# Two fused transformer blocks on eight cores: the first loads, the start of the value products and the norm sums are rearranged

### What does this kernel compute?

```python
def rmsnorm(x, g):
    y = x * lax.rsqrt(jnp.mean(x * x, axis=-1, keepdims=True) + EPS)
    return y * g

def first_block(x, mem, ...):                 # x: 1 x 1024 x 1024, fp32
    h = rmsnorm(x, norm_g)
    proj = h @ w_in                           # sb_v, sb_k, sb_q are 512 columns of it each
    y_sb = stick_breaking_attention(heads(sb_q), heads(sb_k), heads(sb_v)) * silu(sb_gate)
    ...                                       # a pooling mixer and a memory attention beside it
    return x + concat([y_pool, y_sb, y_mem]) @ w_out

def reference(...):
    x = first_block(x, mem, ...)
    return second_block(x, ...)               # a short convolution layer, then windowed attention
```

### What does the change do?

The loads of the first stage: value weights of one chunk come in two transfers (one pair of heads, then the other three) where there were four; the first chunk's weights are issued by ScalarE instead of SyncE; tokens of the first chunk come as two pieces of 384 columns, those of chunks 1 to 3 as 768 columns, and the last 256 columns of chunks 0 to 3 as one transfer after chunk 4. These columns are cast, squared and reduced by steps of their own (`rest_hi`, `rest_lo`). VectorE, not ScalarE, casts the first chunk's weights. TensorE runs 12 products of a tile of zeros from the start and 4 more once the first tokens have landed. The norm sums `xnorm0`, `xnorm1` are made after the first key product instead of before it, from an fp32r high and low half of `acc`, and some PSUM banks change places.

```diff
+WAKE = (12, 4)
+FIRST_COLS = 768
+HEAD = FIRST_COLS // 2
...
-USES += [("vtok", 6), ("v6", 7), ("v7", 6), ("xnorm0", 0), ("xnorm1", 1), ("k00", 2), ("k01", 3), ("q0", 4)]
+USES += [("vtok", 6), ("v6", 7), ("v7", 6), ("k00", 0), ("xnorm0", 2), ("xnorm1", 3), ("k01", 1), ("q0", 4)]
...
+        idle = at("idle", 147, [P], F32)
+        acc_hi, acc_lo = at("acc_hi", 139, [S], F32R), at("acc_lo", 203, [S], F32R)
+        xsr = at("xsr", 139, [4, S - FIRST_COLS], F32)
...
+        def value_weights(eng, done, a, z):
+
+            cols = slice(P * a, P * z)
+            eng.dma_start(values[2][:, 0, a:z, :].rearrange("p k m -> p (k m)"), wall[B_V[0]][:, cols])\
+                .then_inc(sig(done), 16)
+            eng.dma_start(values[2][:, 1:PAIRS, a:z, :].rearrange("p n k m -> p n (k m)"),
+                          wall[B_V[1]:B_V[-1] + 1:B_V[2] - B_V[1], :, cols].rearrange("n p d -> p n d"))\
+                .then_inc(sig(done), 16)
...
+            tokens("x_first0", 0, slice(0, HEAD))
             sy.dma_start(vec[:, :], vecs).then_inc(sig("vec_in"), 16)
-
-            tokens(0, slice(0, HALF))
-            first_weights(0)
-            tokens(0, slice(HALF, S))
-            first_weights(1)
-            tokens(1)
-            value_weights(1)
-            tokens(2)
-            tokens(3)
-            value_weights(2)
-            tokens(4)
-            tokens(5)
-            value_weights(3)
-            tokens(6)
-            tokens(7)
+            tokens("x_first1", 0, slice(HEAD, FIRST_COLS))
+            value_weights(sy, "v_first1", 1, 2)
+            tokens("x_in1", 1, slice(0, FIRST_COLS))
+            value_weights(sy, "v_in1", 2, 4)
+            tokens("x_in2", 2, slice(0, FIRST_COLS))
+            tokens("x_in3", 3, slice(0, FIRST_COLS))
+            value_weights(sy, "v_in2", 4, 6)
+            tokens("x_in4", 4, slice(0, S))
+            sy.dma_start(xin[:, 0:4, FIRST_COLS:], xT[:, 0:4, FIRST_COLS:]).then_inc(sig("x_rest"), 16)
+            tokens("x_in5", 5, slice(0, S))
+            value_weights(sy, "v_in3", 6, KC)
+            tokens("x_in6", 6, slice(0, S))
+            tokens("x_in7", 7, slice(0, S))
...
+            def rest_hi():
+                sc.wait_ge(sig("x_rest"), 16)
+                for k in range(4):
+                    sc.activation(xh[:, k, FIRST_COLS:], xin[:, k, FIRST_COLS:], ACT.Copy,
+                                  scale=vec[:, V_G1 + k:V_G1 + k + 1]).then_inc(sig("rest_hi"), 1)
+                sc.activation(xsr[:, :, :], xin[:, 0:4, FIRST_COLS:], ACT.Square).then_inc(sig("rest_square"), 1)
...
+            value_weights(sc, "v_first0", 0, 1)
             sc.preload_act_table_set("natural_log_exp_and_others")
             sc.wait_ge(sig("vec_in"), 16)
             first_tokens_hi(0)
-            first_weights_hi(0)
             first_tokens_hi(1)
             first_weights_hi(1)
...
                 tokens_square(k)
+                if k == 4:
+                    rest_hi()
...
             for j in range(6):
                 values_out(j)
+            sc.activation(acc_hi[:, :], acc[:, :], ACT.Copy).then_inc(sig("acc_hi"), 1)
             values_hi(0)
...
+            copy_hi(B_K[1])
             token_norm(0)
             token_norm(1)
-            copy_hi(B_K[1])
...
+            def first_weights_hi():
+
+                ve.wait_ge(sig("v_first0"), 32)
+                ve.tensor_copy(values[0][:, :, 0, :], values[2][:, :, 0, :]).then_inc(sig("wv_first"), 1)
...
+            def rest_lo():
+
+                for k in range(4):
+                    ve.wait_ge(sig("rest_hi"), k + 1)
+                    tokens_lo(k, slice(FIRST_COLS, S), done="rest_lo")
+                ve.wait_ge(sig("rest_square"), 1)
+                ve.tensor_reduce(acc[:, FIRST_COLS:], xsr[:, :, :].rearrange("p k t -> p t k"), AX, ALU.add)\
+                    .then_inc(sig("rest_sum"), 1)
...
+            ve.memset(idle[:, :], 0.0).then_inc(sig("idle_zero"), 1)
+            first_weights_hi()
             ve.wait_ge(sig("vec_in"), 16)
-            tokens_lo(0, slice(0, HALF), 1)
+            tokens_lo(0, slice(0, HEAD), 1)
             first_weights_lo(0)
-            tokens_lo(0, slice(HALF, S), 2)
+            tokens_lo(0, slice(HEAD, FIRST_COLS), 2)
             first_weights_lo(1)
             for k in range(1, KC):
-                tokens_lo(k)
+                tokens_lo(k, slice(0, FIRST_COLS if k < 4 else S))
+                if k == 4:
+                    rest_lo()
                 tokens_sum(k)
...
+            ve.wait_ge(sig("acc_hi"), 1)
+            ve.tensor_tensor(acc_lo[:, :], acc[:, :], acc_hi.bitcast(F32)[:, :], ALU.subtract).then_inc(sig("acc_lo"), 1)
             values_step(0)
...
+            pe.wait_ge(sig("idle_zero"), 1)
+            for n in WAKE:
+                for _ in range(n):
+                    pe.matmul(bank("vtok", slice(0, P)), idle[:, :], idle[:, :], start=True, stop=True)
+                pe.wait_ge(sig("x_first0"), 16)
...
+            pe.wait_ge(sig("rest_hi"), 4)
+            pe.wait_ge(sig("rest_lo"), 4)
             for j in (6, 7):
...
+            keys(0, 0)
+            pe.wait_ge(sig("acc_lo"), 1)
             for a in range(2):
-                both(f"xnorm{a}", ones, acc[:, HALF * a:HALF * a + HALF], HALF)
-            keys(0, 0)
+                cols = slice(HALF * a, HALF * a + HALF)
+                open_bank(f"xnorm{a}")
+                pe.matmul(bank(f"xnorm{a}"), behind[:, 0, :], acc_hi[:, cols], start=True, stop=False)
+                filled(pe.matmul(bank(f"xnorm{a}"), behind[:, 0, :], acc_lo[:, cols], start=False, stop=True), f"xnorm{a}")
             keys(0, 1)
```

More of the change, by code:

```diff
@@ L392, in pair, with tokens @@
                         .then_inc(sig(f"pair_in{s}"), 16)
-            def tokens(k, part=slice(0, S)):
-                done = "x_rest" if part.start else f"x_in{k}"
+            def tokens(done, k, part):
                 sy.dma_start(xin[:, k, part], xT[:, k, part]).then_inc(sig(done), 16)
[L398 to L407, removed]
             def values_back(n):
@@ L762, in value_weights_hi @@
                 ks = slice(2 * q, 2 * q + 2)
-                sc.wait_ge(sig(f"v_in{q}"), 16 * PAIRS)
+                sc.wait_ge(sig(f"v_in{q}"), 32)
                 sc.activation(values[0][:, :, ks, :], values[2][:, :, ks, :], ACT.Copy).then_inc(sig("wv_hi"), 1)
             def first_weights_hi(k):
-                sc.wait_ge(sig(f"v_first{k}"), 16 * PAIRS)
+                sc.wait_ge(sig(f"v_first{k}"), 32)
                 sc.activation(values[0][:, :, k, :], values[2][:, :, k, :], ACT.Copy).then_inc(sig("wv_hi"), 1)
             def first_tokens_hi(a):
-                part = slice(HALF * a, HALF * a + HALF)
-                sc.wait_ge(sig("x_rest" if a else "x_in0"), 16)
+                part = slice(HEAD * a, HEAD * a + HEAD)
+                sc.wait_ge(sig(f"x_first{a}"), 16)
                 sc.activation(xh[:, 0, part], xin[:, 0, part], ACT.Copy, scale=vec[:, V_G1:V_G1 + 1]).then_inc(sig("xh_hi"), 1)
@@ L777, in tokens_hi @@
                 sc.wait_ge(sig(f"x_in{k}"), 16)
-                sc.activation(xh[:, k, :], xin[:, k, :], ACT.Copy, scale=vec[:, V_G1 + k:V_G1 + k + 1])\
+                part = slice(0, FIRST_COLS if k < 4 else S)
+                sc.activation(xh[:, k, part], xin[:, k, part], ACT.Copy, scale=vec[:, V_G1 + k:V_G1 + k + 1])\
                     .then_inc(sig("xh_hi"), 1)
@@ L783, in tokens_square @@
                     sc.wait_ge(sig("sq_used"), k - 2)
-                sc.activation(acc[:, :] if k == 0 else xsq[k % 2][:, :], xin[:, k, :], ACT.Square)\
+                part = slice(0, FIRST_COLS if k < 4 else S)
+                sc.activation(acc[:, part] if k == 0 else xsq[k % 2][:, part], xin[:, k, part], ACT.Square)\
                     .then_inc(sig("sq_ready"), 1)
+            def rest_hi():
[4 more added lines that the diff above has]
+                sc.activation(xsr[:, :, :], xin[:, 0:4, FIRST_COLS:], ACT.Square).then_inc(sig("rest_square"), 1)
             def values_out(j):
@@ L1318, in value_weights_lo @@
                 ks = slice(2 * q, 2 * q + 2)
-                ve.wait_ge(sig("wv_hi"), q + 2)
+                ve.wait_ge(sig("wv_hi"), q + 1)
                 ve.tensor_tensor(values[1][:, :, ks, :], values[2][:, :, ks, :], values[3][:, :, ks, :], ALU.subtract)\
@@ L1323, in first_weights_lo, with tokens_lo @@
             def first_weights_lo(k):
-                ve.wait_ge(sig("wv_hi"), k + 1)
+                ve.wait_ge(sig("wv_hi" if k else "wv_first"), 1)
                 ve.tensor_tensor(values[1][:, :, k, :], values[2][:, :, k, :], values[3][:, :, k, :], ALU.subtract)\
                     .then_inc(sig("wv_lo"), 1)
-            def tokens_lo(k, part=slice(0, S), turn=0):
-                ve.wait_ge(sig("xh_hi"), turn or k + 2)
-                ve.scalar_tensor_tensor(xl[:, k, part], xin[:, k, part], vec[:, V_G1 + k:V_G1 + k + 1],
```

(23 more changed lines are left out.)

### What did one profiled run look like?

How to read it: one execution, slowest core, us unless ns; L and a number is a source line. 1 busy time by engine, 2 the same in 40 slices (tenths; PEclk the granted TensorE clock), 3 DMA queues, 4 the chain that set the end, 5 groups by cost and what they waited for, 6 DMA issues and landing times.

```text
span 463.9 us, 7251 instructions; the slowest of 8 cores (462.4 to 463.9 us)
## 1 busy us (share of the span) xinstructions
PE 449.7 (97%) x2830; PEld 390.9 (84%) x2830; DVE 216.5 (47%) x405; ACT 227.1 (49%) x408; POOL 190.9 (41%) x118
## 2 busy tenths in 40 slices
PE   4899999999999999999999999999999999999997
PEld 3688787787788779778898999999999998878775
DVE  2686544444554466565646453333333221525322
ACT  4682563633425645886327755444444832335600
POOL 0004023312424105687723949988888720002300
PEclk9999999999999999999999999999999999999999
DMA  7990454233023023212743755656666799962001
GB/s 146 242 295 12 136 162 156 76 106 92 0 60 123 0 92 98 93 46 65 210 134 89 230 150 191 182 183 188 182 187 184 192 278 347 334 217 91 0 2 45
DMA packets 22602, 65.13 MB, mean 140 GB/s; under 512 B 3244, under 2 KB 7468, under 8 KB 22568
## 3 DMA queue, kind: packets, MB, share of 16 engines
q1 hardware_dynamic: 22568, 64.67, 46.7%
HBM read 62.04 MB, written 0.52 MB: 135 GB/s over the span
## 4 chain that ended last, share of the span: by engine, by line
PE 88%; DVE 3%; DMA 3%; ACT 2%; SPq 1%; issue 1%; DVEq 0%
PE ps L1736 15%; PE ps L1737 14%; PE ps L1738 14%; PE ps L2208 9%; PE ps L2110 8%; PE ps L1764 3%; PE ps L1943 3%; PE ps L1969 3%; PE ps L1794 3%; PE ps L1780 3%; DMA xin<-in_x 2%; PE ps L2193 1%; PE ps L2277 1%; PE ps L1748 1%; PE ps L1815 1%
## 5 line engine op out<-in xcount | busy, mean ns | idle before, releaser
L490 POOL TENSOR_TENSOR weights_a<-weights_in_a,weights_a 128x1024 fp32r<-128x1024 f32 x46 | 109.5, 2393 | 107.6 <-ACT weights_a L638 107.2
L1737 PE MATMUL ps<-xl,weights_a 128*128 128x258 f32 (+3 forms) x376 | 111.7, 297 | 0.0
L1737 PEld LDWEIGHTS ps<-xl,weights_a 128*128 128x128 f32 x376 | 71.2, 189 | 1.5
L1736 PE MATMUL ps<-xh,weights_a 128*128 128x258 f32 (+3 forms) x216 | 68.8, 319 | 0.0
L1738 PE MATMUL ps<-xh,weights_a 128*128 128x258 f32 (+3 forms) x216 | 66.4, 307 | 0.0
L638 ACT ACTIVATE weights_a<-weights_in_a 128x1024 fp32r<-128x1024 f32 x46 | 48.2, 1055 | 25.0 <-DMA weights_in_a<-in_w 25.0
L1736 PE MATMUL ps<-xl,weights_a 128*128 128x258 f32 (+1 forms) x176 | 49.9, 283 | 0.2 <-DVE xl L1532 0.2
L1738 PE MATMUL ps<-xl,weights_a 128*128 128x258 f32 (+1 forms) x176 | 49.5, 281 | 0.0
L1160 DVE TENSOR_TENSOR split_a<-ps,split_a 128x512 fp32r<-128x512 f32 (+1 forms) x32 | 20.9, 655 | 56.2 <-ACT split_a L657 56.2
L1736 PEld LDWEIGHTS ps<-xh,weights_a 128*128 128x128 f32 x216 | 40.7, 188 | 7.1 <-issue 5.6
L2110 PE MATMUL ps<-weights_a,xh 128*128 128x512 f32 x128 | 35.5, 406 | 8.8 <-ACT weights_a L769 6.8
(11 more groups left out here) (279 smaller groups left out, 948.1 us busy)
## 6 DMA issues: line engine op xcount, KB each, us to landing
weights_in_a<-in_w SPq DMA_DIRECT2D x70, 512.0 KB, 4.0
weights_in_b<-in_w SPq DMA_DIRECT2D x20, 512.0 KB, 4.0
weights_in_c<-in_w SPq DMA_DIRECT2D x8, 512.0 KB, 9.8
xin<-in_x SPq DMA_DIRECT2D x7, 512.0 KB, 10.8
vback<-vtok SPq DMA_DIRECT2D x4, 448.0 KB, 3.5
weights_in_a<-in_w SPq DMA_DIRECT2D x12, 128.0 KB, 9.1
xs<-in_x SPq DMA_DIRECT2D x1, 1032.0 KB, 10.5
weights_in_e<-in_w SPq DMA_DIRECT2D x2, 512.0 KB, 13.9
```

The lines of the kernel that those rows point to most:

```text
L490: pool.tensor_tensor(wlo[s][:, :, :], wraw[s][:, :, :], whf[s][:, :, :], ALU.subtract).then_inc(sig(f"w_lo{s}"), 1)
L1736: pe.matmul(dst, whi[s][:, k, :], a, start=(n == 0), stop=False)
L1737: pe.matmul(dst, whi[s][:, k, :], z, start=False, stop=False)
```

### How long did it take before?

| | |
|---|---|
| time before, median of 3 runs | 487.7 us (466.15 to 514.49) |
| the profiled execution's own time | 465.71 us |
| its span on the slowest core | 463.9 us |
| TensorE busy | 449.7 us, 97% of the span |
| VectorE, ScalarE, GpSimd busy | 216.5, 227.1, 190.9 us |
| granted TensorE clock, all 40 slices | 9 tenths or more |
| chain that ended last | PE 88%, DVE 3%, DMA 3%, ACT 2% |

### What happened to the run time?

New time over old: 0.996, so close to no change.

The changed kernel takes 465.23 us (median of 11 runs, 462.67 to 485.47), the kernel before in the same comparison 466.63 us. The ratio is 0.996, 95% interval 0.9945 to 0.9975: 1.9 us faster. A second comparison of the same two kernels gave 0.9945 (0.9925 to 0.9964), 2.6 us. The prediction had said 3.7 us from the profiled run, or 4.6 us from the median. (Executions in which a whole die ran some per cent slower are left out of the ratios; that is why the slowest run lies so far from the median.)

What follows compares the result with a forecast made beforehand. TensorE was taken to set the time, waiting for loads before the third chunk and hardly pausing afterwards. From 465.7 us, 2.9 for the loads and 0.8 for the norm sums were subtracted: 462.0 us, between 459.0 and 466.0.

Steps and rivals of the forecast that it cites:

- Loads: First stage: about 2.2 MB instead of 2.6 MB queued up to the third chunk's tokens; that chunk starts 2.9 us sooner.
- the 4 us lost ahead of the third chunk: TensorE from 6.76 to 19.30 us: 36 products need 8.3 of 12.5 us; some 4 us lost, besides the start.
- Zero products: First chunk: zero products and VectorE's cast help it, but loads still end last, so nothing was added for them.
- Norm sums: On TensorE: 1.72 us in a row become four fp32r products of 0.23 us, 0.9 us: 0.8 us less.
- The far end: End of the kernel: TensorE hardly pauses afterwards, so gains of 2.9 and 0.8 us should both reach it.
- strongest way to the other side: Late columns and extra halves delay token sums or first scores over 4 us, or weights arrive late: about 467 us.

### Why the prediction found the gains and missed the time

The main cause: on a typical core the change is worth 3.3 us (463.8 to 460.5), but the time is that of the slowest of eight cores, and the zero products that wake TensorE early make that core later in the mean. In 9 of 18 runs the slowest core was one with a lower granted clock; those runs take 465.5 us in the mean, the others 463.6. In the profiled run TensorE on that core ran dry for 2.63 us before the second chunk of tokens and then worked at half its clock. With more zero products in that pause no clock fell and the ratio was 0.9931, which is 3.2 us less; as it stands the change brought 1.9 us (2.6 in the second comparison) where 3.7 were forecast. Two executions of the changed kernel were traced; the second had no such wait over 1.56 us, no fall, and took 463.18 us. That the falls in the other runs lie behind the same pause is argued from the filled pause and not seen.

Taken one after the other, the parts moved the cores like this (a typical core, then the slowest, means over the runs): the loads 463.8 to 461.8 and 465.4 to 463.1; the norm sums on top of them to 461.0 and 462.0; the zero products last to 460.5 and 462.8. So a typical core wins 2.0, 0.8 and 0.5 us, and the slowest wins 2.3 and 1.1 and gives 0.8 back: 2.6 us. The measured 1.9 us of the first comparison have an interval of about 1.2 to 2.6.

**Loads: the size was partly luck.** The prediction said that fewer bytes ahead of the third chunk start it 2.9 us sooner. The work that follows the eight chunks did start 2.6 us sooner on the six cores with a full clock (a mean of 42.6 us after 45.2 on all eight before). But the loads alone, without zero products, brought only 1.4 us there in their profiled run (43.75 us), and 2.0 us at the end of a typical core, so the term was too large and the rest came with the zero products. The prediction took the 4 us lost ahead of the third chunk for waits for loads, and read them from the one core on the page. On that core the waits were 1.87 us ahead of the second chunk and 0.22 ahead of the third; the other half went into TensorE's own slow first products.

```profile
19.30 1.62 PE L2110 MATMUL ps<-weights_a,xh 128*128 128x512 f32 x6 [0.22 <-ACT xh L778]
```

On three of the eight cores the chain of the kernel before shows no wait for the third chunk's tokens at all. On core 3 the products of the first two chunks (36) run into those of the third:

```profile
7.45 11.18 PE ps L2110 x36
18.69 24.77 PE ps L2110 x108
```

**Zero products: the step that failed.** The prediction granted that they help the first chunk, "but the loads still end last, so I add nothing for them". After the change the third chunk's loads no longer end last: TensorE waits for the second chunk. On the slowest core the high halves of the third chunk's tokens were cast by 16.40 us, the very time that the prediction gave for its start, and TensorE came to them only at about 19.6 us (the last 6 of these 12 products, 0.23 us each):

```profile
15.48 0.92 ACT L781 ACTIVATE xh<-xin,vec 128x768 fp32r<-128x768 f32 x1
18.21 2.89 PE L2148 MATMUL ps<-weights_a,xh 128*128 128x512 f32 x12
```

On core 0, where the wait was 0.23 us and the clock stayed, it came to them at about 16.3 us. Before the change the first products ran at half rate, 6 in about 2.9 us where later ones take 1.5, and this spread the work over the wait for the second chunk. The Trainium skill, page "TensorE: Matmul & The Clock Gate", Part 1, puts it as "the default state is throttled, and activity releases the throttle"; the trace agrees, with 0.45 to 0.49 us per product at the start and 0.23 afterwards. With TensorE woken early, on six cores of the profiled run the first chunk ends at 10.8 to 11.8 us and the second starts, when its tokens are cast, at 12.1 to 13.8 us, and on two of them the granted clock then fell to 0.50 behind waits of 1.89 and 2.63 us. That made 126 products take 30.4 us instead of 28.8. The slowest core started the next work at 45.89 us, no sooner than the latest core before the change (45.83); against core 0 it was 3.3 us late, 1.6 by the clock and 1.7 by its tokens, which landed later.

Three runs show it from three sides. The zero products alone, put into the kernel before, changed nothing measurable (ratio 1.0011, 0.9994 to 1.0028) and gave a lower clock in 32 of 80 spans, against 14 of 272 without them. Ten more zero products in the pause of the changed kernel, 2.2 us of work for nothing, took the falls away (0 of 48) and brought the slowest core from 462.8 to 461.9 us, although the typical core lost 0.7 us. Without any zero products the slowest core ended at 462.0 us, 0.8 sooner than with them, and the typical core at 461.0, 0.5 later; these two sizes rest on four runs and are rough.

**Norm sums.** The forecast of 0.8 us less is borne out: 1.72 us of fp32 products became 0.91 us of fp32r ones, the first key product ahead of them did not wait, and with the old sums put back a typical core ended at 461.5 us instead of 460.5.

**The far end.** The prediction held that TensorE hardly pauses afterwards and that both gains reach the end. On the typical core they do: 2.6 and 0.8 make 3.4, and 3.3 us are left. TensorE was busy for all 80.0 us from 20 to 100 us on each of the eight cores, before and after. Its strongest way to the other side, late columns and extra halves that hold up the token sums or the first scores, did not happen. The fall of the clock was not among its rivals.

What stays open: the intervals of the ratios overlap (0.9945 to 0.9975 and 0.9925 to 0.9964 for the changed kernel, 0.9909 to 0.9953 with the pause filled), so how much time the pause costs is known only roughly: 0.9 us in the mean of the slowest cores (462.8 against 461.9). Why core 7's tokens landed 1.7 us after core 0's was not tried. And why a wait of about 1.9 us brings a fall on one core and not on another was not tried.

### What carries over to other kernels?

Before waking TensorE early, find what it will wait for next: here the slowest core ended 0.8 us later with full-rate work that ran dry than with half-rate work that lasted until the data were there, so wake it for the tokens of the second step, not the first. With several cores, read the view of the cores beside the page and take each term of a sum from all of them, because the time follows the slowest core, and a change that widens the spread gives back part of what it wins. Where a pause cannot be removed, a few products on zeros inside it are cheap to try.

### What did the runs show of the hardware that was not expected?

- In the profiled runs the granted clock fell to about half on six cores behind waits of 1.85 to 3.00 us between stretches at the full rate. Waits of 1.73 and 1.93 us on other cores of the same runs, and one of 1.87 us in the kernel before, were followed by none.
- One fall, at 44 us in the kernel without zero products, came about 1 us behind 8 fp32 products of only 2 columns each, where TensorE had waited 0.13 us from 40 to 44 us. It cost 1.6 us (48 products in 12.64 us instead of 11.05). Its cause was not tried; the same products were followed by no fall on the other seven cores.
- The granted clock reads 1.00 in the first windows of the kernel before, while the products there take 0.45 to 0.49 us instead of 0.23: the slow start is seen in the lengths, not in that column.
